# A differential-attention stage: the product with V moved to the head of each slot, and another share-out of the filler matmuls

### Which function is being tuned?

```python
# DEPTH = 2 layers; SEQ 1024, 16 meta tokens, D_MODEL 1024; 4 differential heads of 64 (two halves of 32)
def differential_attention(q, k, v, ...):
    ...
    for i in range(nb):                      # 128 query rows, causal key prefix
        ...
        s1 = jnp.einsum('bhqd,bhkd->bhqk', q1[:, :, sl], k1[:, :, :lk]).astype(f32) * scale
        s2 = jnp.einsum('bhqd,bhkd->bhqk', q2[:, :, sl], k2[:, :, :lk]).astype(f32) * scale
        a = (jax.nn.softmax(jnp.where(m, s1, NEG_BIG), axis=-1)
             - lam * jax.nn.softmax(jnp.where(m, s2, NEG_BIG), axis=-1))
        outs.append(jnp.einsum('bhqk,bhkd->bhqd', a.astype(v.dtype), v[:, :, :lk]))
    out = rms_norm(jnp.concatenate(outs, axis=2), norm_g) * (1.0 - lam_init)
    return _unheads(out)

def short_gated_conv(gate_b, gate_c, h, conv_w, valid):
    u = gate_c * h * valid[None, :, None]
    ...
    conv = sum(conv_w[j] * u_pad[:, j:j + length] for j in range(CONV_K))
    return gate_b * conv

# in each layer: proj = h @ w_in[l]; its columns go to stick-breaking attention, differential
# attention and the gated convolution; then the output projection, layer norm and a mixture of experts
```

### What was edited?

In a slot TensorE now makes the product of unit u-3 first, then the transposes of unit u-2, the scores of unit u, and the filler. The waits that guard the shared bank, and VectorE's reading of the product, move by one slot with it. Units with separate meta columns count double when the 432 filler matmuls are shared out, and the last of the three convolution taps is due one slot sooner.

```diff
@@ stage constants
-            DF_FILL = filler_ends([1] * U, ALL_CHUNKS - SB_CHUNKS, 3 * KD)
+            DF_FILL = filler_ends([2 if first_key(i) else 1 for _, i, _ in UNITS], ALL_CHUNKS - SB_CHUNKS, 3 * KD)
@@ unit_scores
                         if k00:
-                            pe.wait_ge(df_o_taken, u - 3)
+                            pe.wait_ge(df_o_taken, u - 2)
@@ unit_weighted
-                        with_meta = [x for x in range(u + 1, min(u + 4, U)) if first_key(UNITS[x][1])]
+                        with_meta = [x for x in range(u + 1, min(u + 3, U)) if first_key(UNITS[x][1])]
@@ TensorE
                         for u in range(pr * U // 2, (pr + 1) * U // 2):
+                            if u >= 3:
+                                unit_weighted(u - 3)
                             if u >= 2:
                                 transposes(u - 2)
                             unit_scores(u)
                             fill(SB_FILL[-1] + DF_FILL[u] - filled)
                             filled = SB_FILL[-1] + DF_FILL[u]
-                            if u >= 3:
-                                unit_weighted(u - 3)
                     for u in range(U, U + 3):
+                        unit_weighted(u - 3)
                         if u - 2 < U:
                             transposes(u - 2)
-                        unit_weighted(u - 3)
@@ VectorE
-                    for u in range(U + 4):
+                    for u in range(U + 3):
                         for g in chunks_due(DF_FILL, u, SB_CHUNKS, 1):
                             conv_part(g)
-                        if 0 <= u - 4:
-                            unit_out(u - 4)
+                        if 0 <= u - 3:
+                            unit_out(u - 3)
                         if u < U:
                             maxima(u, 0)
                             maxima(u, 1)
                         if 0 <= u - 1 < U:
                             difference(u - 1)
-                        taps_due(DF_FILL, u, SB_CHUNKS, (1, 1, 2))
+                        taps_due(DF_FILL, u, SB_CHUNKS, (1, 1, 1))
```

### What did one profiled run look like?

How to read it: one execution, slowest core, us unless ns; L and a number is a source line. 1 busy time by engine, 2 the same in 40 slices (tenths; PEclk the granted TensorE clock), 3 DMA queues, 4 the chain that set the end, 5 groups by cost and what they waited for, 6 DMA issues and landing times. The chain is left out here.

```text
span 2288.5 us, 34429 instructions
## 1 busy us (share of the span) xinstructions
PE 1767.3 (77%) x10508; PEld 1522.5 (67%) x10509; DVE 1232.0 (54%) x2326; ACT 835.3 (37%) x1818; POOL 657.1 (29%) x810
## 2 busy tenths in 40 slices
PE   4999999989769816874259999999896996288722
PEld 4888887878657715773147888888785775177611
DVE  2135765645433374783931456656365333667858
ACT  2225775534311013662111266755354111156511
POOL 2232111312411132442751501013123112334345
PEclk8999999969878857998569999999697987599955
DMA  7651022101441037874646511121013112288554
GB/s 233 201 204 48 19 85 84 38 28 56 139 148 65 37 92 217 286 259 175 220 126 197 188 38 36 68 84 38 28 56 125 55 61 80 89 276 272 201 207 169
DMA packets 181422, 287.76 MB, mean 126 GB/s; under 512 B 13921, under 2 KB 128609, under 8 KB 181105
## 3 DMA queue, kind: packets, MB, share of 16 engines
q1 hardware_dynamic: 152400, 181.00, 24.1%
q10 hardware_dynamic: 16208, 58.86, 6.8%
q0 software_dynamic: 12672, 46.14, 6.2%
HBM read 205.55 MB, written 91.95 MB: 130 GB/s over the span
## 5 line engine op out<-in xcount | busy, mean ns | idle before, releaser
L847 PE MATMUL ps<-act_hi,cw_lo 128*128 128x346 f32 (+1 forms) x576 | 200.0, 347 | 0.0
L853 PE MATMUL ps<-act_hi,cw_hi 128*128 128x346 f32 (+1 forms) x576 | 192.7, 335 | 0.0
L850 PE MATMUL ps<-act_lo,cw_hi 128*128 128x346 f32 (+1 forms) x576 | 192.4, 334 | 0.0
L2161 PE MATMUL ps<-cst,nrm 128*128 128x128 f32 x144 | 35.4, 427 | 165.2 <-POOL nrm L2136 165.2
L238 PE MATMUL ps<-act_hi,w_lo 128*128 128x346 f32 (+1 forms) x384 | 127.9, 333 | 39.6 <-POOL w_lo L727 36.1
L238 PE MATMUL ps<-wo_hi,mix_lo 128*128 128x512 f32 x288 | 128.5, 446 | 30.5 <-DVE wo_lo L609 28.4
L1377 DVE TENSOR_REDUCE df_stat<-ps 16x1 f32<-16x16 f32 (+8 forms) x144 | 100.8, 700 | 86.9 <-PE ps L966 86.6
L246 PE MATMUL ps<-qk 64*128 64x512 f32 (+15 forms) x1080 | 140.3, 369 | 3.9 <-issue 3.4
L2161 PEld LDWEIGHTS ps<-cst,nrm 128*128 128x128 f32 x144 | 28.2, 224 | 172.7 <-issue 172.7
L1217 DVE TENSOR_TENSOR cw_lo<-c_raw,cw_hi 128x1024 fp32r<-128x1024 f32 x24 | 42.4, 1766 | 185.6 <-ACT cw_hi L1066 185.6
L1158 ACT ACTIVATE prob<-ps,df_stat 16x16 f32<-16x16 f32 (+8 forms) x144 | 100.1, 696 | 99.9 <-DVE df_stat L1381 99.6
(11 more groups left out here) (261 smaller groups left out, 4958.5 us busy)
## 6 DMA issues: line engine op xcount, KB each, us to landing
y_slots<-y_out ACTq DMA_DIRECT2D x52, 512.0 KB, 3.4
res<-h_rows SPq DMA_DIRECT2D x36, 512.0 KB, 5.3
e_raw<-in_w_gate_dram SPq DMA_DIRECT2D x32, 512.0 KB
e_raw<-in_w_up_dram SPq DMA_DIRECT2D x32, 512.0 KB
e_raw<-in_w_down_dram SPq DMA_DIRECT2D x32, 512.0 KB, 6.0
h_rows<-nrm ACTq DMA_DIRECT2D x28, 512.0 KB, 2.6
w_raw<-in_w_in_dram SPq DMA_DIRECT2D x24, 512.0 KB, 5.8
c_raw<-in_w_in_dram SPq DMA_DIRECT2D x24, 512.0 KB, 4.4
```

The lines of the kernel that those rows point to most:

```text
L847: pe.matmul(ps[:, bank, 0:c1 - c0], cw_lo[c % 2][:, k, :], act_hi[:, k, c0:c1], start=k == 0, stop=False)
L850: pe.matmul(ps[:, bank, 0:c1 - c0], cw_hi[c % 2][:, k, :], act_lo[:, k, c0:c1], start=False, stop=False)
L853: last = pe.matmul(ps[:, bank, 0:c1 - c0], cw_hi[c % 2][:, k, :], act_hi[:, k, c0:c1], start=False, stop=k == KD - 1)
L2161: last = pe.transpose(ps[:, 2 * r + j, k * P:(k + 1) * P], nrm[r][:, kk * P:(kk + 1) * P], C["ident"])
```

### How fast was the old version?

| | before |
|---|---|
| time, median of 3 runs | 2285.91 us (2285.36 to 2292.71) |
| profiled execution, its own time | 2290.82 us |
| its span | 2288.5 us |
| TensorE matmul (PE) busy | 1767.3 us (77%) |
| TensorE weight load (PEld) busy | 1522.5 us (67%) |
| VectorE (DVE) busy | 1232.0 us (54%) |
| ScalarE (ACT) busy | 835.3 us (37%) |
| GpSimd (POOL) busy | 657.1 us (29%) |
| mean granted TensorE clock | 0.854 |

### What was expected?

The prediction took TensorE, the busiest engine in the differential stage, to set the pace by its stream's order. Stalls of +72 us, less 16 returned, left +56; the clock added +23, giving 2365 us, range 2320 to 2435.

### Did it help?

New time over old: 1.0785, so slower.

| | before | after |
|---|---|---|
| time, median | 2285.64 us (4 runs, 2281.28 to 2292.71) | 2466.26 us (4 runs, 2461.35 to 2469.47) |
| ratio to before | | 1.0785, 95% interval 1.0752 to 1.0818 |
| span of the profiled execution | 2288.5 us | 2459.0 us |
| PE busy | 1767.3 us | 1871.9 us |
| DVE busy | 1232.0 us | 1231.5 us |

The change makes the kernel 7.9% slower. VectorE and ScalarE do the same work in the same time. TensorE runs the same 10508 matmuls, and its busy time grows by 104.6 us.

A forecast was written before the change was run, and what follows sets the result against it.

The forecast's parts named there:

- Slower, and why: Whole kernel: chunks ending inside slots make TensorE wait on the one filler bank; slower 91%, within 0.3% 3%, faster 6%.
- The slot that it worked out: Differential stage: scores end 431.78 us, difference 435.07, bank free near 435.7, product ends 438.1 instead of 435.13: 3.0 us late.
- The stalls: Filler chunk starts in the differential stage: 15 stalls at 2.4 us, +36 us per layer, +72 in all.
- What the doubled filler gives back: Units with separate meta columns: waits ahead of the product come back, 8.2 us per layer, 16 in all.
- the forecast had 56: Differential stages of both layers: +72 us of stalls less 16 of returned waits leaves +56.
- The clock: Differential stages: more idle time lowers the granted clock in further slots, +23 us for both layers, very uncertain.
- The reorder: TensorE's order in a slot: no instruction added or removed; one shorter tail slot, worth about a microsecond per layer.

### Why the prediction had the cause right and the size wrong

The main cause of the measured 181 us is that filler chunks now end inside slots. All filler accumulates in one PSUM bank, which VectorE or ScalarE reads one slot later, behind the maxima and difference or the exponentials of the current unit. TensorE therefore stands for 0.7 to 5.1 us at 16 chunk starts in each layer (39.2 and 41.0 us), and its granted clock in the stage falls from 0.885 to 0.72, on the mean of both layers, which adds 104.9 us to its busy time. Three runs show it, beside 2283.31 us of the kernel before: with the new share-out alone, in the old order, the kernel took 2480.55 us; with the old shares shifted by six matmuls and nothing else changed it took 2505.12 us; with the new order and the doubled filler kept, but every chunk ending with a slot, it took 2253.38 us, ratio 0.9871 to the kernel before. That the bank's late reader sets the length of the stalls is shown by a fourth: with each chunk read in the slot in which it ends, they shrank to 25.5 and 24.4 us per layer. A second bank for the filler was not tried.

Point by point:

- **Slower, and why.** The prediction named the one bank, the late readers and the 16 chunks that end inside a slot. The trace has those 16 stalls. The slot that it worked out, with VectorE's difference ending 3.6 us after the last matmul of the scores begins and the bank free 0.6 us later, is there too: the difference ends 3.6 us after it (450.91 to 454.48), the read of 0.51 us follows, and the next filler matmul starts 4.1 us after it.
- **The stalls, forecast as 36 us per layer from 15 stalls of 2.4 us.** Measured: 39.2 and 41.0 us of idle time ahead of chunk starts, 16 stalls of 2.5 us on average. The sum was near. That the mean fitted so well is partly luck: it had 3.0 us for a middle unit and near 2 for shorter ones, and priced no longer ones; the stalls of the first layer run from 0.7 to 5.1 us, and the misses on both sides cancel.
- **What the doubled filler gives back, forecast as 16 us.** The idle time ahead of the product fell from 8.2 us in each layer to 1.8 and 3.3, so 11 us came back. All idle time of TensorE in the two stages grew by 67.5 us, where the forecast had 56. Close.
- **The clock, forecast as 23 us: this term was mis-sized, and it is the step that failed.** The same instructions kept TensorE busy for 509.6 us in the two stages, 404.7 before: 104.9 us more. The prediction saw in the profile before that the clock could be 0.56 in a stretch, and still took the fall as a small addition for a few slots. It should have been worked out over the whole stage. At the lower level a filler matmul starts every 0.29 us where it was 0.16, and the profile of the kernel before showed the clock low beside idle gaps of only 1.5 to 3.1 us in a row of four slots: 0.76 from 460 to 480 us, 0.56 to 500 us and 0.61 to 520 us, with these gaps:

```profile
469.44 2.79 PE L995 MATMUL ps<-v_rows,a_t 16*128 16x64 f32 x14 [3.13 <-issue]
483.71 3.83 PE L995 MATMUL ps<-v_rows,a_t 16*128 16x64 f32 x16 [1.53 <-issue]
499.39 2.51 PE L995 MATMUL ps<-v_rows,a_t 16*128 16x64 f32 x16 [1.62 <-issue]
513.76 3.59 PE L995 MATMUL ps<-v_rows,a_t 16*128 16x64 f32 x18 [1.93 <-issue]
```

The change makes gaps of 0.7 to 5.1 us in nearly every second slot of both stages. A mean clock of 0.72 between the levels 1 (2.4 GHz) and 0.5 (1.2 GHz) means, as an estimate, that TensorE ran at the lower one for about 56% of the stage, (1 - 0.72) / 0.5, where it was 23% before.
- **The range of 2320 to 2435 us** missed the measured 2466 us by this term: with 105 in place of 23 the sum is 2447, while the idle time, 11 us above the forecast, would by itself have left it inside, at 2376. Both together give 2458; the profiled execution took 2461.
- **The reorder, forecast as worth about nothing.** Alone it took 2293.0 us, ratio 1.0044 (1.0023 to 1.0064), so it is a small loss of some 10 us. In its stages TensorE's idle time is as before (21.4 us for 20.4) and the clock slightly lower (0.865 for 0.885); that this makes the 10 us is not shown.

That the stalls bring the clock down is shown as far as this: shifting the chunk ends of the kernel before, which adds no work, brought 72 us of idle time and 147 us of busy time in the two stages; the changed kernel's doubled filler with whole chunks, without the stalls, had a clock of 0.945. It is not shown that the fall follows the amount of idle time. With the chunks read one slot earlier the stalls took 25.5 and 24.4 us per layer in place of 39.2 and 41.0, and the kernel 2403.29 us, but the clock was 0.79 in one layer and 0.72 in the other. Up to the ninth stall the two layers ran alike (0.78 and 0.80); behind it they had 0.80 and 0.63. What decides between these stays open.

The Trainium skill bears on this in "TensorE: Matmul & The Clock Gate", section "A second HAM failure mode: psum-queue depth-cycling". (HAM is that page's name for the monitor that sets TensorE's clock.) It tells of a kernel in which TensorE idles briefly and often between groups of matmuls while cycling through PSUM banks, so that its clock keeps swinging between two levels and the throughput drops. The traces here agree in the brief idling and the two levels, with one bank in place of several: stalls of 2.5 us on average, 16 in a layer, filler matmuls that start 0.16 us apart ahead of a stall of 3.61 us and 0.29 us behind it, and a mean clock of 0.72.

Why the bank must be read before the next chunk starts, no run here shows. The Trainium skill states in "PSUM — Partial Sum Buffer", section "PSUM bank collisions raise a hardware error", that TensorE writing and another engine reading collide when they do so at the same time in the same bank and quadrant of partitions, and that a kernel should guard PSUM by bank and quadrant.

### What carries over to other kernels?

When filler work accumulates in a single bank, the size of its share per slot is not free: let each accumulation end where its reader already stands, and where that can't be, read it before the long work of the slot. Here the kernel with doubled filler in the meta units was 1.3% faster with whole chunks and 7.9% slower with chunks that ended inside slots; the earlier read, with chunks ending inside slots, still left it 5.1% slower (2403.29 us beside 2286.89). When a change adds gaps to a TensorE-bound stage, price the whole stage at the lower clock level too; that term was larger here than the gaps themselves.

### What did the runs show of the hardware that was not expected?

- Stalls of 2.5 us on average between groups of matmuls, none above 5.2 us, held the mean granted clock of a whole stage low: 0.65 with 17 stalls, one in every second slot (42.3 us in the layer), 0.68 with 16 (41.6 us). Behind a stall of 3.61 us filler matmuls started 0.29 us apart, where they started 0.16 us apart ahead of it.
- The clock is not a function of the idle time. Two stages of one kernel with the same instructions and 29.0 and 27.2 us of idle time had 0.79 and 0.72, and lengths of 260.9 and 281.5 us. The changed kernel and the share-out alone have nearly the same idle time in their two stages (87.9 and 89.0 us), but 0.72 and 0.68, and took 2466.26 and 2480.55 us.
